# V products before transposes in the paired attention of a three-layer transformer kernel

## The chip, the cores and the metric

The kernel runs on one core of a Trainium2 chip. The metric is the device time of one execution in microseconds (us); three runs of the kernel before gave 1560.6 to 1562.7, median 1560.9. The core has five engines with a queue each: PE (TensorE: matmuls, and transposes as matmuls with the identity), DVE (VectorE), ACT (ScalarE), POOL (GpSimd) and SP (SyncE, which issues the DMAs). An engine works its queue in order; a wait at its head holds what stands behind it.

## The reference, cut to what matters

Three transformer layers on 256 tokens of width 1024. The change touches the attention of the first two: layer 0 has sparse attention over chosen keys and attention over a block, layer 1 has compressed, selected and windowed attention. Cut to the shape that matters, per head:

```
s = jnp.einsum('bqhd,bkhd->bhqk', q, k).astype(jnp.float32) * scale
p = masked_softmax(s, m).astype(v.dtype)
o = jnp.einsum('bhqk,bkhd->bqhd', p, v)
```

In layer 1 three such results are added with a gate on each:

```
o = gc[..., 0:1] * o_c + gc[..., 1:2] * o_s + gc[..., 2:3] * o_w
```

All other parts (projections, cross-attention to a memory, feed-forward, the third layer with its experts) are the same in both kernels.

## The kernel before, in words

The attention of a layer is cut into items. An item has two branches, each a head's 128 queries against 128 or 256 keys. In layer 0 there are 16 items of 128 + 256 = 384 score columns. In layer 1 there are 32, whose branches are the selected and the windowed attention of one head and one half of the queries: for the first half of the queries an item has 256 columns, for the second 512, and pairs of the two kinds alternate.

`attention` exists on PE (L2070), DVE (L1312) and ACT (L803), with `scale_probs` (L705) on POOL. Each runs through turns `t = 0, 2, 4, ...`, with two items at a time, up to `n + 6`. The order of the work is written out by hand in each engine's loop and tied together by semaphores:

- PE, turn t: the scores of items t and t+1 (L2082), after `item_masked` says that DVE is done with both score banks; then the transposes of the probabilities of items t-4 and t-3 (L2090), each after POOL's `prob_scaled` and after its transpose bank has been emptied (`turn_free`, L2025: the bank was last used two items back); then the V products of items t-6 and t-5 (L2097, L2105), after `emptied` (L2034) says that both transposes of that pair are copied.
- DVE, turn t: the reciprocal of the sums of item t-2 (L1320; in layer 1 times the gate, L1323), scale and mask and row minimum of item t (L1331); the same for t-1 and t+1; then the copy of the transposes of item t-4 from PSUM into `probt[0]` (L1340). In layer 0's first four turns the choice of the best keys (`best_keys`, L1648) follows. Where a head bank is complete, its low part (L1348) comes last, after ACT's high part.
- ACT, turn t: exp of items t and t+1 (L815), then the copy of the transposes of item t-3 into `probt[1]` (L825); where a head bank is complete, its high part (L829).
- POOL: multiplies the probabilities of one item after the other by its reciprocals (L713).

There are two score banks, two transpose banks (`TB`), two tiles `probt`, two tiles `masked` and four tiles `prob`. Three waits guard the reuse of tiles and matter here. The exp of item i writes into the `prob` tile of item i-4, so ACT waits for that item's transposes:

```
act.wait_ge(item_masked, g + 1)
if i >= 4:
    act.wait_ge(turned, run.batch + i - 3)
```

The copies into `probt` (L825, L1340) write over the transposes of item i-2, so they wait for its V product:

```
act.wait_ge(turned, run.batch + i + 1)
if i >= 2:
    act.wait_ge(pved, run.outs + i - 1)
```

And the mask of item i follows the reciprocal of item i-2 in DVE's queue, which waits for that item's exp (L1319).

The cross-attention to the memory has a function of its own (L2110), which is not touched. Behind the paired attention PE goes on with a product (`product`, L1998) whose weights are loaded and split ahead.

Of the kernel before, what the change touches and what calls it, by code (L numbers as in the profile page):

```python
# [39 lines left out]
P = 128  # L40
# [192 lines left out]
def build(nc, a, out):  # L233
    ctx = ExitStack()
    with ctx:
        def sb(name, shape, dt=F32):
            return ctx.enter_context(nc.sbuf_tensor("t_" + name, shape, dt))

        def sem(name):
            return ctx.enter_context(nc.semaphore(name))  # L240
# [22 lines left out]
        ident = sb("ident", [P, P])  # L263
# [52 lines left out]
        turned, turn_act, turn_dve = sem("turned"), sem("turn_emptied_act"), sem("turn_emptied_dve")  # L316
        scored, item_masked, exped = sem("scored"), sem("item_masked"), sem("exped")
        item_weighed, prob_scaled, pved = sem("item_weighed"), sem("prob_scaled"), sem("pved")
# [133 lines left out]
        def turn_bank(n):  # L452
            return (SCB if n in plan.turn_in_scores else TB)[n % 2]
# [1534 lines left out]
        def _(pe):  # L1988
            def mm3(dst, lhi, llo, rhi_, rlo_, start, stop):

                pe.matmul(dst, lhi, rhi_, start=start, stop=False)  # L1991
                pe.matmul(dst, lhi, rlo_, start=False, stop=False)  # L1992
                return pe.matmul(dst, llo, rhi_, start=False, stop=stop)  # L1993
# [31 lines left out]
            def turn_free(n):  # L2025

                if n >= 2:
                    if plan.turn_act[n - 1]:
                        pe.wait_ge(turn_act, plan.turn_act[n - 1])
                    if plan.turn_dve[n - 1]:  # L2030
                        pe.wait_ge(turn_dve, plan.turn_dve[n - 1])
                return turn_bank(n)

            def emptied(n):  # L2034

                pe.wait_ge(turn_act, plan.turn_act[n]) if plan.turn_act[n] else None
                pe.wait_ge(turn_dve, plan.turn_dve[n]) if plan.turn_dve[n] else None
# [32 lines left out]
            def attention(items, run):  # L2070

                n = run.n
                for t in range(0, n + 6, 2):
                    if t < n:
                        g = run.first + t
                        if t or run.first >= 2:
                            pe.wait_ge(item_masked, g)
                        for m in range(2):
                            for i in (t, t + 1):
                                it = items[i]  # L2080
                                b_ = it.branches[m]
                                ins = pe.matmul(SCB[(run.first + i) % 2][:, it.at[m]:it.at[m] + b_.nk], b_.q, b_.k, start=True, stop=True)  # L2082
                                if m == 1:
                                    ins.then_inc(scored, 1)
                    if 0 <= t - 4 < n:
                        for i in (t - 4, t - 3):
                            pe.wait_ge(prob_scaled, run.outs + i + 1)
                            bank = turn_free(run.batch + i)
                            for b in range(items[i].width // P):
                                ins = pe.transpose(bank[:, P * b:P * b + P], run.prob[(run.first + i) % 4][:, P * b:P * b + P], ident[:, :])  # L2090
                            ins.then_inc(turned, 1)
                    if 0 <= t - 6 < n:
                        two = (t - 6, t - 5)
                        emptied(run.batch + t - 4)
                        for i in two:
                            if items[i].first:
                                pe.matmul(items[i].branches[0].out, items[i].first[0], items[i].first[1], start=True, stop=False)  # L2097
                        for m in range(2):
                            blocks_ = len(items[two[0]].branches[m].v)
                            for b in range(blocks_):  # L2100
                                for i in two:
                                    it = items[i]
                                    b_ = it.branches[m]
                                    a_ = it.at[m] + P * b
                                    ins = pe.matmul(b_.out, b_.v[b], run.probt[i % 2][:, a_:a_ + P], start=b == 0 and not it.first,  # L2105
                                                    stop=b == blocks_ - 1 and (m == 1 or not it.first))
                                    if m == 1 and b == blocks_ - 1:
                                        ins.then_inc(pved, 1)

            def mem_attention(items, run, s_):  # L2110

                for t in range(8):
                    if t < 4:
                        it, g = items[t], run.first + t
                        if t % 2 == 0:
                            emptied(s_["mqturn"] + 1 + t // 2)
                        pe.wait_ge(exped, g - 1)
                        for m, b_ in enumerate(it.branches):
                            ins = pe.matmul(SCB[g % 2][:, it.at[m]:it.at[m] + b_.nk], b_.q, b_.k, start=True, stop=True)
                        ins.then_inc(scored, 1)  # L2120
                    if t == 1:
                        pe.wait_ge(slab_act, s_["mq"][1].done_act)
                        pe.wait_ge(slab_dve, s_["mq"][1].done_dve)
                        turns(s_["mqturn"] + 1, JOBSM[2:4], drain=False)
                    if 0 <= t - 3 < 4:
                        i = t - 3
                        pe.wait_ge(prob_scaled, run.outs + i + 1)
                        bank = turn_free(run.batch + i)
                        for b in range(4):
                            ins = pe.transpose(bank[:, P * b:P * b + P], run.prob[i][:, P * b:P * b + P], ident[:, :])  # L2130
                        ins.then_inc(turned, 1)
                    if 0 <= t - 4 < 4:
                        i = t - 4
                        emptied(run.batch + i + 1)
                        for m, b_ in enumerate(items[i].branches):
                            for b, v in enumerate(b_.v):
                                a_ = T * m + P * b
                                ins = pe.matmul(b_.out, v, run.probt[i % 2][:, a_:a_ + P], start=b == 0, stop=b == C - 1)
                        ins.then_inc(pved, 1)
# [69 lines left out]
            for l in range(2):  # L2209
                s = L[l]  # L2210
                if l == 0:
# [25 lines left out]
                    pe.wait_ge(slab_act, M[1]["kv"][-1].done_act)  # L2237
                    pe.wait_ge(slab_dve, M[1]["kv"][-1].done_dve)
                    attention(items0(), s["heads"])
                else:  # L2240
                    half_t(s["hturn"], 0, xsrc, flag("ff_added0"), 1)
# [19 lines left out]
                    for n in range(2):  # L2261
                        r = slice(DH * n, DH * n + DH)
                        for j in range(CMP_LEN):
                            ins = pe.matmul(SCB[n][0:DH, 0:75].rearrange("p (g n) -> p g n", g=5), CMPW[r, j, :],  # L2264
                                            KCVT[r, :, j:j + CMP_STRIDE * (N_CMP - 1) + 1:CMP_STRIDE], start=j == 0, stop=j == CMP_LEN - 1)
# [19 lines left out]
                    bank = turn_free(s["kcturn"])  # L2285
                    pe.transpose(bank[:, 0:P], KCN.rearrange("p a d -> p (a d)"), ident[:, :]).then_inc(turned, 1)
                    emptied(s["kcturn"] + 1)
                    for c in range(C):
                        if c:
                            pe.wait_ge(flag("cmp_read"), c)  # L2290
                        for h in range(16):
# [3 lines left out]
                            ins = pe.matmul(SCB[half_][:, at_:at_ + 32], feat[r, T * jq + P * c:T * jq + P * c + P],  # L2295
                                            KCT[r, 32 * g:32 * g + 32], start=True, stop=True)
# [3 lines left out]
                    for c in range(C):  # L2300
                        pe.wait_ge(flag("cmp_prob"), c + 1)
                        bank = turn_free(s["cmpturn"] + c)
                        for g in range(4):
                            ins = pe.transpose(bank[:, P * g:P * g + P], CP[c][:, P * g:P * g + P], ident[:, :])
                        ins.then_inc(turned, 1)
                    emptied(s["cmpturn"] + 2)
                    attention(items1(), s["heads"])
                product(s["out"], ahi, alo, ready=lambda i: pe.wait_ge(heads_lo, s["heads"].banks + 2 * i + 2),
                        between=lambda group:
# [59 lines left out]
            for b in range(2):  # L2369
                bank = turn_free(N["yturn"] + b)  # L2370
                for n in range(2):
                    ins = pe.matmul(bank[:, T * n:T * n + T], POOLW[:, 2 * b + n, :], POOLT[:, 2 * b + n, :], start=True, stop=True)
# [19 lines left out]
            for c in range(C):  # L2392
                for k in range(KC):
                    ins = mm3(SCB[1][:, 20 * c:20 * c + 20], bhi[:, k, P * c:P * c + P], blo[:, k, P * c:P * c + P],
                              rhi[:, k, :], rlo[:, k, :], k == 0, k == KC - 1)
# [93 lines left out]
            for n in range(N_RUN + 1):  # L2489
                g, i = n // PER_GRP, n % PER_GRP  # L2490
# [54 lines left out]
```

## Time and profile before

| | us |
|---|---|
| median of three runs | 1560.9 |
| lowest and highest | 1560.6, 1562.7 |
| the profiled execution | 1562.71 |
| its span, first to last instruction | 1560.8 |
| PE busy in the span | 1395.4 (89%) |
| DVE busy | 1070.6 (69%) |
| ACT busy | 746.4 (48%) |
| POOL busy | 87.9 (6%) |
| mean granted TensorE clock | 0.936 |

The profile is of one execution. Busy shares are means over stages with different limits, so a stage is read from its own stretch of the timeline. In the rows below a line of the timeline gives the start in us from the start of the span, the duration in us, the engine (PEld is PE's weight load), the line of the code, the operation, out<-in with the shapes, a count, and in brackets how long the engine stood idle before it and what ended that. The granted clock is a share of full speed: 1.00 is 2.4 GHz, 0.5 is 1.2 GHz.

### The profile page before, as it was taken

Reading aid. Unit: us, or ns where it says so; the run is one execution under the profiler, and the core shown is the slowest. Engines: PE = TensorE matmul, PEld = TensorE weight load, DVE = VectorE, ACT = ScalarE, POOL = GpSimd, SP = SyncE. Lnnn points to the kernel's source line nnn. Section 1 sums busy time; section 2 is a strip of 40 time slices with the busy share of each in tenths; the row PEclk is TensorE's granted clock in tenths of the full one; section 3 lists DMA queues with packets and bytes.
Section 4 is the critical chain, followed back from the end, with each engine's and each line's share of the span. In section 5 each row is a group of like instructions: output and inputs, shape, how many; then the busy total and the mean of one; then the engine's idle time right before and its main releaser. Section 6 shows DMA issues by size and latency. Waiting matters only on the chain.

```text
span 1560.8 us, 18380 instructions
## 1 busy us (share of the span) xinstructions
PE 1395.4 (89%) x6769; PEld 1152.0 (74%) x6769; DVE 1070.6 (69%) x1745; ACT 746.4 (48%) x925; POOL 87.9 (6%) x177
## 2 busy tenths in 40 slices
PE   6879697999989868888999988988879999999996
PEld 4767486788878755676888867876768787888884
DVE  4885776655556766585555558776568888979795
ACT  5344443444435216544444443463336767676673
POOL 0000301000000004301000000510000000000000
PEclk9999798999999767999999999999979999999997
DMA  6444033555654300042655545443539797989790
GB/s 227 157 137 147 1 107 105 180 188 183 192 163 152 124 14 2 20 156 69 201 189 188 188 128 167 156 162 124 216 134 372 264 355 282 355 285 356 282 356 29
DMA packets 123509, 277.62 MB, mean 178 GB/s; under 512 B 15382, under 2 KB 68780, under 8 KB 108076
## 3 DMA queue, kind: packets, MB, share of 16 engines
q1 hardware_dynamic: 121168, 275.99, 51.8%
q8 instruction: 46, 0.75, 0.2%
q10 hardware_dynamic: 2268, 0.65, 0.2%
q14 instruction: 27, 0.22, 0.0%
HBM read 275.57 MB, written 1.05 MB: 177 GB/s over the span
## 4 chain that ended last, share of the span: by engine, by line
PE 71%; DVE 17%; ACT 5%; issue 3%; DMA 2%; ACTq 0%; POOL 0%; DVEq 0%; SPq 0%
PE bank L1991 20%; PE bank L1993 19%; PE bank L1992 19%; DVE t_wlo L1174 2%; PE bank L2415 2%; DVE t_wlo L1185 2%; DMA t_raw<-in_ab_w_in 1%; ACT t_whi L766 1%; PE bank L2082 1%; PE bank L2264 1%; PE bank L2065 1%; PE bank L2105 1%; PE bank L2090 1%; DVE t_z L1331 1%; PE bank L2056 1%
## 5 line engine op out<-in xcount | busy, mean ns | idle before, releaser
L1174 DVE TENSOR_TENSOR t_wlo<-t_raw,t_whi 128x2048 fp32r<-128x2048 f32 (+3 forms) x144 | 315.9, 2203 | 147.3 <-ACT t_whi L753 145.1
L1991 PE MATMUL bank<-t_whi,t_ahi 128*128 128x512 f32 (+3 forms) x832 | 332.3, 399 | 32.1 <-DVE t_wlo L1174 13.9
L753 ACT ACTIVATE t_whi<-t_raw 128x2048 fp32r<-128x2048 f32 (+3 forms) x144 | 263.6, 1840 | 155.3 <-PE bank L1993 140.3
L1991 PE MATMUL bank<-t_whi,t_bhi 128*128 128x512 f32 (+1 forms) x800 | 314.3, 393 | 21.7 <-DVE t_z L1880 6.6
L1992 PE MATMUL bank<-t_wlo,t_ahi 128*128 128x512 f32 (+3 forms) x832 | 327.0, 393 | 0.0
L1993 PE MATMUL bank<-t_whi,t_alo 128*128 128x512 f32 (+3 forms) x832 | 326.2, 392 | 0.0
L1993 PE MATMUL bank<-t_whi,t_blo 128*128 128x512 f32 (+1 forms) x800 | 308.1, 385 | 0.0
L1992 PE MATMUL bank<-t_wlo,t_bhi 128*128 128x512 f32 (+1 forms) x800 | 307.9, 385 | 0.0
L1991 PEld LDWEIGHTS bank<-t_whi,t_ahi 128*128 128x128 f32 x832 | 160.3, 193 | 70.7 <-issue 29.1
L1991 PEld LDWEIGHTS bank<-t_whi,t_bhi 128*128 128x128 f32 x800 | 152.5, 191 | 53.5 <-issue 19.0
L1993 PEld LDWEIGHTS bank<-t_whi,t_alo 128*128 128x128 f32 x832 | 160.3, 193 | 32.6
L1992 PEld LDWEIGHTS bank<-t_wlo,t_ahi 128*128 128x128 f32 x832 | 160.7, 193 | 30.6
L1993 PEld LDWEIGHTS bank<-t_whi,t_blo 128*128 128x128 f32 x800 | 152.3, 190 | 30.4
L1992 PEld LDWEIGHTS bank<-t_wlo,t_bhi 128*128 128x128 f32 x800 | 152.6, 191 | 28.1
L1185 DVE TENSOR_TENSOR t_wlo<-t_raw,t_whi 128x2048 fp32r<-128x2048 f32 x51 | 116.2, 2287 | 26.3 <-ACT t_whi L766 26.0
L766 ACT ACTIVATE t_whi<-t_raw 128x2048 fp32r<-128x2048 f32 x51 | 97.9, 1919 | 40.4 <-PE bank L1993 40.3
L1185 DVE TENSOR_TENSOR t_wlo<-t_memo,t_whi 128x2048 fp32r<-128x2048 f32 x35 | 79.8, 2287 | 23.5 <-ACT t_whi L766 23.3
L766 ACT ACTIVATE t_whi<-t_memo 128x2048 fp32r<-128x2048 f32 x35 | 67.0, 1918 | 30.0 <-PE bank L1993 27.2
L1185 DVE TENSOR_TENSOR t_wlo<-t_feat,t_whi 128x2048 fp32r<-128x2048 f32 x34 | 77.6, 2286 | 4.9 <-ACT t_whi L766 4.6
L766 ACT ACTIVATE t_whi<-t_feat 128x2048 fp32r<-128x2048 f32 x34 | 65.2, 1919 | 24.9 <-PE bank L1993 24.8
L862 ACT ACTIVATE t_shared<-bank,t_half_scale 128x256 f32<-128x256 f32 x44 | 18.5, 470 | 76.7 <-PE bank L1993 73.5
L713 POOL TENSOR_TENSOR t_feat<-t_feat,t_item_inv 128x128 f32<-128x128 f32 (+1 forms) x64 | 30.8, 508 | 364.0 <-DVE t_item_inv L1323 363.9
(372 smaller groups left out, 1431.1 us busy)
## 6 DMA issues: line engine op xcount, KB each, us to landing
t_raw<-in_ffn_w_in SPq DMA_DIRECT2D x88, 512.0 KB, 4.7
t_raw<-in_ffn_w_out SPq DMA_DIRECT2D x22, 1024.0 KB, 4.9
t_raw<-in_w_in SPq DMA_DIRECT2D x18, 1024.0 KB, 5.1
t_raw<-in_exp_w_up SPq DMA_DIRECT2D x18, 1024.0 KB, 6.7
t_raw<-in_exp_w_down SPq DMA_DIRECT2D x18, 1024.0 KB, 6.8
t_raw<-in_exp_w_gate SPq DMA_DIRECT2D x15, 1024.0 KB, 7.2
t_memo<-in_exp_w_gate SPq DMA_DIRECT2D x13, 1024.0 KB, 7.3
t_feat<-in_exp_w_up SPq DMA_DIRECT2D x13, 1024.0 KB, 7.0
```

The costliest lines, as they stand in the source:

```text
L713: ins = pool.tensor_tensor(pn, pn, item_inv[:, 2 * t + n:2 * t + n + 1].broadcast_to([P, nk]), ALU.mult)
L753: act.activation(whi[slot][:, 0:n], raw[slot][:, 0:n], ACT.Copy).then_inc(hi_done, 1)
L766: act.activation(whi[u % RING][:, :], RAW[slot], ACT.Copy).then_inc(hi_done, 1)
L862: act.activation(silu[:, c, 0, :], TB[c][:, 0:FB], ACT.Tanh, scale=half_scale[:, c:c + 1]).then_inc(ff_tanh, 1)
L1174: dve.tensor_tensor(wlo[slot][:, 0:n], raw[slot][:, 0:n], whi[slot][:, 0:n].bitcast(F32), ALU.subtract).then_inc(lo_done, 1)
L1185: dve.tensor_tensor(wlo[u % RING][:, :], RAW[plan.raw_slot(u)], whi[u % RING][:, :].bitcast(F32), ALU.subtract).then_inc(lo_done, 1)
L1331: ins = dve.tensor_tensor_reduce(run.masked[g % 2][:, s_], SCB[g % 2][:, s_], b_.bias, -it.scale, -TAKEN, ALU.add, ALU.min, item_min[:, 2 ...
L1991: pe.matmul(dst, lhi, rhi_, start=start, stop=False)
L1992: pe.matmul(dst, lhi, rlo_, start=False, stop=False)
L1993: return pe.matmul(dst, llo, rhi_, start=False, stop=stop)
L2056: ins = pe.transpose(bank[:, T * n + P * c:T * n + P * c + P], src(c, 2 * b + n), ident[:, :])
L2415: ins = pe.matmul(y_bank(g, k // 4)[:, P * (k % 4):P * (k % 4) + P], x[:, c, k:D:KC], PICK[g % 2][:, c, :], start=c == 0, stop=c == 1)
```

## The change

In PE's `attention` loop the two blocks of a turn change places: the V products of items t-6 and t-5 now come before the transposes of items t-4 and t-3. All waits stay with their blocks. No other engine's loop changes.

```diff
                                 if m == 1:
                                     ins.then_inc(scored, 1)
-                    if 0 <= t - 4 < n:
-                        for i in (t - 4, t - 3):
-                            pe.wait_ge(prob_scaled, run.outs + i + 1)
-                            bank = turn_free(run.batch + i)
-                            for b in range(items[i].width // P):
-                                ins = pe.transpose(bank[:, P * b:P * b + P], run.prob[(run.first + i) % 4][:, P * b:P * b + P], ident[:, :])
-                            ins.then_inc(turned, 1)
                     if 0 <= t - 6 < n:
                         two = (t - 6, t - 5)
                         emptied(run.batch + t - 4)
...
                                     if m == 1 and b == blocks_ - 1:
                                         ins.then_inc(pved, 1)
+                    if 0 <= t - 4 < n:
+                        for i in (t - 4, t - 3):
+                            pe.wait_ge(prob_scaled, run.outs + i + 1)
+                            bank = turn_free(run.batch + i)
+                            for b in range(items[i].width // P):
+                                ins = pe.transpose(bank[:, P * b:P * b + P], run.prob[(run.first + i) % 4][:, P * b:P * b + P], ident[:, :])
+                            ins.then_inc(turned, 1)
```

PE's queue in layer 1, one narrow turn before the change: scores (L2082), transposes (L2090, the operand is `t_ident`), V products (L2097 and L2105, into the head banks). In brackets stand the semaphores that a row waits for.

```order
L2082 MATMUL bank<-t_feat 128x128 [waits item_masked]
L2082 MATMUL bank<-t_feat 128x128
L2082 MATMUL bank<-t_z,t_feat 128x128 x2
L2090 MATMUL bank<-t_ident,t_feat 128x128 [waits turn_emptied_dve,turn_emptied_act,prob_scaled]
L2090 MATMUL bank<-t_ident,t_feat 128x128
L2090 MATMUL bank<-t_ident,t_feat 128x128 [waits turn_emptied_dve,turn_emptied_act,prob_scaled]
L2090 MATMUL bank<-t_ident,t_feat 128x128
L2097 MATMUL bank<-t_shared,t_z 64x128 [waits turn_emptied_dve,turn_emptied_act]
L2097 MATMUL bank<-t_shared,t_z 64x128
L2105 MATMUL bank<-t_shared,t_z 64x128 x8
```

The same turn after the change; the V products are now lines 2090 and 2098, the transposes line 2107.

```order
L2082 MATMUL bank<-t_feat 128x128 [waits item_masked]
L2082 MATMUL bank<-t_feat 128x128
L2082 MATMUL bank<-t_z,t_feat 128x128 x2
L2090 MATMUL bank<-t_shared,t_z 64x128 [waits turn_emptied_dve,turn_emptied_act]
L2090 MATMUL bank<-t_shared,t_z 64x128
L2098 MATMUL bank<-t_shared,t_z 64x128 x8
L2107 MATMUL bank<-t_ident,t_feat 128x128 [waits turn_emptied_dve,turn_emptied_act,prob_scaled]
L2107 MATMUL bank<-t_ident,t_feat 128x128
L2107 MATMUL bank<-t_ident,t_feat 128x128 [waits turn_emptied_dve,turn_emptied_act,prob_scaled]
L2107 MATMUL bank<-t_ident,t_feat 128x128
```

The wait for both copies of the older pair (`turn_emptied_dve`, `turn_emptied_act`) moved from behind the four transposes to ahead of them.

ACT's queue in the same stretch of layer 1, a wide turn and the narrow one behind it, is the same in both kernels: two exps of two branches each, then the copy.

```order
L815 ACTIVATE t_feat,t_item_sum<-t_z,t_item_min 128x256 [waits turned,item_masked]
L815 ACTIVATE t_feat,t_item_sum<-t_z,t_item_min 128x256
L815 ACTIVATE t_feat,t_item_sum<-t_z,t_item_min 128x256 [waits turned,item_masked]
L815 ACTIVATE t_feat,t_item_sum<-t_z,t_item_min 128x256
L825 ACTIVATE t_shared<-bank 128x512 [waits pved,turned]
L815 ACTIVATE t_feat,t_item_sum<-t_z,t_item_min 128x128 [waits turned,item_masked]
L815 ACTIVATE t_feat,t_item_sum<-t_z,t_item_min 128x128
L815 ACTIVATE t_feat,t_item_sum<-t_z,t_item_min 128x128 [waits turned,item_masked]
L815 ACTIVATE t_feat,t_item_sum<-t_z,t_item_min 128x128
L825 ACTIVATE t_shared<-bank 128x256 [waits pved,turned]
```

Nothing moved on ACT, DVE, POOL or SP; `turned`, for which the exps wait, is now raised by the last group of PE's turn.

## Rows read from the trace of the kernel before

**Rows 1.** The page's part 4, the chain that ended last, by engine.

```profile
PE 71%; DVE 17%; ACT 5%; issue 3%; DMA 2%; ACTq 0%; POOL 0%; DVEq 0%; SPq 0%
```

**Rows 2.** Busy time by stretch, layer 1: us, busy (x count) of each engine, granted clock, DMA.

```profile
587.60:651.30 63.70, 51.83 (x480) 37.95 (x480) 37.12 (x211) 37.75 (x147) 30.82 (x64) 0.86 0.01 2
```

**Rows 3.** Timeline, layer 1: ACT's copies of wide transposes, first three and last.

```profile
601.45 0.58 ACT L825 ACTIVATE t_shared<-bank 128x512 f32<-128x512 f32 x1
...
607.67 0.57 ACT L825 ACTIVATE t_shared<-bank 128x512 f32<-128x512 f32 x1
...
614.69 0.57 ACT L825 ACTIVATE t_shared<-bank 128x512 f32<-128x512 f32 x1
...
642.92 0.57 ACT L825 ACTIVATE t_shared<-bank 128x512 f32<-128x512 f32 x1
```

**Rows 4.** Busy time by stretch, layer 0 (two) and layer 1 (two).

```profile
170.60:177.00 6.40, 3.72 (x26) 2.45 (x26) 6.06 (x28) 2.22 (x10) 1.88 (x5) 0.64 0.01 4
...
190.00:196.00 6.00, 4.21 (x47) 3.26 (x48) 1.80 (x3) 1.87 (x5) 1.12 (x3) 1.00 0.01 3
...
600.50:606.60 6.10, 5.64 (x63) 4.17 (x60) 4.37 (x26) 4.47 (x19) 3.69 (x8) 1.00 0.02 4
...
613.60:621.50 7.90, 7.24 (x60) 5.20 (x60) 4.33 (x28) 4.54 (x20) 3.90 (x9) 0.78 0.01 2
```

**Rows 5.** Timeline, layer 1: the pieces of the ring.

```profile
599.74 0.44 PE L2097 MATMUL bank<-t_shared,t_z 128*64 128x128 f32 x4
...
600.54 0.30 PEld L2082 LDWEIGHTS bank<-t_feat 64*128 64x128 f32 x4 [0.17 <-issue]
...
602.46 0.44 PE L2097 MATMUL bank<-t_shared,t_z 128*64 128x128 f32 x4
...
603.71 0.30 PEld L2082 LDWEIGHTS bank<-t_feat 64*128 64x128 f32 x4 [0.17 <-issue]
...
604.77 1.09 PE L2090 MATMUL bank<-t_ident,t_feat 128*128 128x128 f32 x8
...
605.68 0.51 ACT L815 ACTIVATE t_feat<-t_z,t_item_min 128x256 f32<-128x256 f32 x1 [1.39 <-DVE t_item_min L1331]
...
608.18 0.40 ACT L815 ACTIVATE t_feat<-t_z,t_item_min 128x128 f32<-128x128 f32 x1
...
608.34 0.41 PE L2090 MATMUL bank<-t_ident,t_feat 128*128 128x128 f32 x2 [0.33 <-issue]
...
609.64 0.19 ACT L815 ACTIVATION_READ_ACCUMULATOR t_feat<-t_z,t_item_min 128x1 f32 x1
...
623.82 1.04 PE L2105 MATMUL bank<-t_shared,t_z 128*64 128x128 f32 x16
...
625.00 0.38 ACT L825 ACTIVATE t_shared<-bank 128x256 f32<-128x256 f32 x1 [0.29 <-PE bank L2105]
```

**Rows 6.** Timeline, layer 1: DVE's copy and the transposes behind it.

```profile
606.77 0.69 DVE L1340 COPY t_shared<-bank 128x512 f32<-128x512 f32 x1 [0.16 <-PE bank L2105]
...
607.61 0.41 PE L2090 MATMUL bank<-t_ident,t_feat 128*128 128x128 f32 x2 [0.23 <-DVE t_shared L1340]
```

**Rows 7.** Timeline, layer 1: the wide exp behind a head bank.

```profile
627.58 0.51 ACT L815 ACTIVATE t_feat<-t_z,t_item_min 128x256 f32<-128x256 f32 x1 [1.71 <-DVE t_item_min L1331]
```

**Rows 8.** Timeline, layer 1: the first turn with a V product.

```profile
598.38 1.42 PE L2090 MATMUL bank<-t_ident,t_feat 128*128 128x128 f32 x8
...
599.47 0.51 ACT L815 ACTIVATE t_feat<-t_z,t_item_min 128x256 f32<-128x256 f32 x1 [1.75 <-PE bank L2090]
```

**Rows 9.** Timeline, layer 0: copy, V product and exps behind the best keys.

```profile
178.24 0.47 ACT L825 ACTIVATE t_feat<-bank 128x384 f32<-128x384 f32 x1
...
180.16 1.55 PE L2105 MATMUL bank<-t_feat,t_z 128*64 128x128 f32 x12
...
180.56 0.40 ACT L815 ACTIVATE t_z<-t_z,t_item_min 128x128 f32<-128x128 f32 x1 [1.37 <-DVE t_item_min L1331]
...
183.77 0.40 ACT L815 ACTIVATE t_z<-t_z,t_item_min 128x128 f32<-128x128 f32 x1 [0.97 <-DVE t_item_min L1331]
```

## The prediction

> **What bounds the kernel now.** I read the page's chain of waits first: TensorE (PE) carries 71% of the span [rows 1]. But the change moves instructions only in the paired attention of the two layers; layer 1's takes 63.7 us [rows 2]. What these stretches lose or win passes on whole, because the product that follows on PE starts directly behind the last V product.
>
> Then the timeline of layer 1. Its turns alternate between narrow pairs (items of 256 columns) and wide ones (512); two turns make a round. ACT's copies of the wide transposes mark the rounds: seven of them lie between 601.45 and 642.92, so six rounds in 41.47 us. Three are plain, as the 6.22 us from 601.45 to 607.67; three hold the split of a head bank on ACT and DVE (L829, L1348), as the 7.02 up to 614.69 [rows 3]. One plain round is longer, about 7.90, with a granted clock of 0.78 in its stretch where the first has 1.00 [rows 4]. PE is busy 5.64 of the 6.10 us of that first plain stretch.
>
> What to see: within a round PE, DVE, POOL and ACT work beside each other. PE transposes an old pair while DVE masks the new pair's scores. An exp must wait until the item four back is transposed, since it writes over that item's probabilities; today it hardly ever waits for that. The narrow exp at 608.18 starts right behind ACT's wide copy of 607.67; the wide exp at 605.68 was released by DVE's mask, not by PE [rows 3, 5].
>
> **The change, part by part.** Nothing is added or removed: no matmul, copy, DMA or wait. The queues of ACT, DVE, POOL and SP keep their order; on PE a V product now stands ahead of the transposes. Three things follow.
>
> *What it frees.* The copy of a transposed item waits for the V product two items back, whose tile it writes over. That product stood behind the transposes, so DVE's copy at 606.77 started only at its end, and the next narrow transposes at 607.61 waited for the copy. Now the product is done before the transposes start, and the chain can lose the copy's 0.69 us and the gap of 0.15 behind it once a round [rows 6].
>
> *What it puts in the way.* A V product needs both copies of its pair, and ACT's is queued behind the two exps of its turn. The transposes now stand behind that product, and the next exps wait for the transposes. That closes a ring: ACT's copy, V product, first item's transposes, two exps, ACT's copy. Before, the V product lay outside it, and so did the first of the two exps. Queued behind the waiting V product on PE are the transposes and the next scores; behind the waiting exp on ACT, the second exp and the copy. PE waits for ACT and ACT for PE, in turn.
>
> *The ring's length*, at a granted clock of 1.00. Narrow turn: wide copy's end at 608.24 to PE at 608.34, 0.10; wide V product, 602.46 until PE's next load at 603.71, 1.25; two transposes 0.41; from the end of a PE group at 624.86 to ACT at 625.00, 0.14; two narrow exps, 608.18 to the end of the last read at 609.83, 1.65; narrow copy 0.38. Sum 3.93. Wide turn: 0.10; narrow V product, 599.74 to 600.54, 0.80; four of eight transposes, half of 1.09, 0.55; 0.14; two wide exps, 605.68 to the copy at 607.67, 1.99; wide copy 0.58. Sum 4.16 [rows 3, 5]. A round takes 8.09. In a round with a head bank DVE's split delays the wide mask: from the narrow copy's end at 625.38 to the wide exp at 627.58 it was 2.20 [rows 5, 7], where the ring has 0.10 + 0.80 + 0.55 + 0.14 = 1.59; so 0.61 more, 8.70.
>
> Six rounds: 3 x 8.09 + 3 x 8.70 = 50.4 against 41.5, **+8.9 us**. Scores, masks, reciprocals and POOL's scaling are costed at nothing: PE issues the next scores behind the transposes while ACT is still in its exps, and of a round POOL is busy 3.69 us, DVE 4.37 [rows 4]. They would cost something only if the ring fell back to some 6 us.
>
> *Entry.* In the first turn with a V product the transposes started at 598.38 and the exp at 599.47 [rows 8]. Now the narrow product comes first, 0.80, or 1.55 at the low clock as layer 0's twelve matmuls at 180.16 [rows 9]; then half of the 1.42, and 0.14. Exp at 600.03 to 600.78, so 0.6 to 1.3; I take the middle, **+0.9**.
>
> *Layer 0.* Its items have 384 columns. In its first turns DVE, which also picks the best keys, sets the time (6.06 of 6.40 us busy [rows 4]) and covers the ring; without that cover each would pay as the later turns do. Then ACT's copy ends at 178.71; 0.10, 1.55, three transposes at 1.42 for eight 0.53, and 0.14 give an exp at 181.03 instead of 180.56. The next came 3.21 later, at 183.77 [rows 8, 9]; the ring needs 0.10 + 0.80 + 0.41 + 0.14, exps between the narrow and the wide ones 1.82, copy 0.47, in sum 3.74. So 0.5 and 0.5, **+1.0**, and the turn after that is set by a head bank in both orders. Ends: 0 if DVE still covers it, 2.0 if the second turn too lies at the low clock.
>
> *The last turns* have no exps, so the ring is open; product and transposes only swap places. Zero.
>
> *The clock.* No row shows this order, so I bound it. In layer 0's last turns, where PE works in short groups between ACT's copies, the granted clock was 1.00; in an earlier stretch, where PE stood waiting for DVE's keys, it was 0.64, so partly 1.2 GHz instead of 2.4 [rows 4]. The new turns, short groups between ACT's copies, look more like the former. Lower end: nothing. Upper end: the ring's PE parts, 1.25 + 0.41 + 0.80 + 0.55 = 3.01, grow as twelve matmuls do from 0.80 to 1.55, by 0.94 of themselves: 2.8 a round, 16.8 over six. I carry one low stretch, as before had one: 7.90 less 6.22, **+1.7**.
>
> The Trainium skill, page "TensorE: Matmul & The Clock Gate", section "A second HAM failure mode: psum-queue depth-cycling", says that a PE which pauses often between groups of matmuls can swing between its two clock levels. By that rule several of the six rounds would lie at 1.2 GHz. The stretch at 0.78 agrees; the first plain one, with such pauses too, stayed at 1.00.
>
> Sum: 8.9 + 0.9 + 1.0 + 1.7 = **+12.5 us**. The profiled execution took 1562.7 us, a span of 1560.8 and 1.9 around it, 1.8 above the median of the runs, 1560.9. On the profiled one the sum gives 1575.2, on the median **1573.4 us**.
>
> **The rivals.**
>
> *The clock falls for half of the rounds or more.* Three rounds at 2.8 in place of the one stretch: 1560.9 + 8.9 + 0.9 + 1.0 + 8.4 = 1580.1. All six, with the upper ends of entry and layer 0: 1560.9 + 8.9 + 1.3 + 2.0 + 16.8 = 1589.9. For it: PE now stands still in every turn. Against it: layer 0's last turns at 1.00. Chance 0.22.
>
> *No change.* DVE's masks set the pace anyway, as in layer 0's first turns, so that the transposes land before them. Then exps would have to start today 1.59 us behind the narrow copy and 1.90 behind the wide one (0.10 + 1.25 + 0.41 + 0.14). With a head bank the first is so (2.20), but the narrow exp at 608.18 stands directly behind the wide copy. Time 1560.9. Chance 0.05.
>
> *Faster.* The early V product frees the copies and nothing else becomes late: 0.69 + 0.15 leave the chain in six rounds, 5.0, and the head bank's extra 7.02 less 6.22 in three, 2.4, since its copies would lie beside the V products. 1560.9 less 7.4 gives 1553.5. It decides where the exps start 1.90 us or more behind the wide copy; the exp at 608.18 speaks against it. Chance 0.03.
>
> **How the numbers follow.** Forecast 0.70, clock 0.22, no change 0.05, faster 0.03. The range leaves out the last two and the upper half of the clock's case. Its low end drops the low stretch, the entry and half of layer 0 (1570.3) and takes 3 us off for shorter gaps in the ring: 1567. Its high end lies at four rounds of low clock: 1583. A measurement of this kernel tells 0.2%, 3.1 us, from no change: slower 0.92, within it 0.05, faster 0.03.
>
> **What would show it.** Right: in layer 1 the first exp of each turn waits for PE's transposes and the V products for ACT's copies; DVE's copies no longer wait for V products; ACT's wide copies lie 8.1 and 8.7 us apart; the attention takes some 75 us. Wrong: exps still released by DVE's masks, or rounds under 7.2 us; or rounds of 8 us while the total stands still, so that a later stretch takes the loss up. Granted clocks of 0.5 to 0.8 in several rounds would show the first rival.

## The result, and the profile after

The changed kernel takes 1574.05 us, the median of six runs (1573.03 to 1575.93). The kernel before took 1562.21 us in six runs beside them (1560.60 to 1563.78). The ratio is 1.0078, with a 95% interval of 1.0065 to 1.0091: slower by 12.2 us by the ratio (10.2 to 14.2); the medians differ by 11.8. The forecast was 1573.4 us, 12.5 more than before. The profiled execution of the changed kernel has a span of 1572.8 us, 12.0 more than before.

On the page the busy time of PE has not moved (1395.8 us after, 1395.4 before): the same work, with more idle time between. The page's chain of waits of the changed kernel shows it. ACT's share rose from 5% to 7% and issue's from 3% to 4% [rows 1], and ACT's exp (L815), which the page of before does not list in the chain, now has 1% of the span.

```profile
PE 70%; DVE 17%; ACT 7%; issue 4%; DMA 2%; ACTq 1%; POOL 0%; DVEq 0%; SPq 0%
PE bank L1991 20%; PE bank L1993 19%; PE bank L1992 19%; DVE t_wlo L1174 3%; PE bank L2415 2%; DVE t_wlo L1185 2%; DMA t_raw<-in_ab_w_in 1%; ACT t_whi L766 1%; ACT t_feat L815 1%; PE bank L2264 1%; PE bank L2098 1%; PE bank L2065 1%; ACT t_whi L753 1%; PE bank L2056 1%; DVE t_z L1331 1%
```

The windows of layer 1's attention of the changed kernel, cut at ACT's wide copies: first the whole, from the first score to the product behind it, then six rounds, then the last turns. The columns are the time, the busy time of each engine with its count of instructions, the granted clock, and the share and rate of the DMAs.

```profile
592.04:665.43 73.39, 52.89 (x480) 39.40 (x480) 39.14 (x211) 37.44 (x147) 30.90 (x64) 0.85 0.01 1
606.88:614.80 7.92, 5.51 (x60) 4.19 (x60) 4.88 (x26) 4.48 (x21) 3.88 (x9) 1.00 0.01 2
614.80:623.29 8.49, 5.58 (x60) 4.19 (x60) 5.03 (x26) 4.95 (x20) 3.57 (x9) 1.00 0.00 0
623.29:632.08 8.79, 7.08 (x60) 5.31 (x60) 4.72 (x30) 4.47 (x20) 4.15 (x9) 0.81 0.01 2
632.08:640.58 8.50, 5.58 (x60) 4.19 (x60) 5.03 (x26) 4.96 (x22) 3.57 (x9) 1.00 0.00 0
640.58:649.86 9.28, 7.08 (x60) 5.38 (x60) 4.80 (x30) 4.47 (x19) 4.14 (x9) 0.82 0.01 4
649.86:658.61 8.75, 6.36 (x52) 4.63 (x52) 4.84 (x23) 4.96 (x22) 3.58 (x9) 0.80 0.00 0
658.61:665.43 6.82, 5.04 (x64) 4.05 (x64) 1.48 (x4) 1.55 (x4) 2.21 (x4) 1.00 0.00 0
```

The stretch takes 73.4 us where it took 63.7 [rows 2]. A plain round at a granted clock of 1.00 takes 7.92 us instead of 6.22, one with a head bank 8.49 instead of 7.02 [rows 3]. Three of the six rounds have a granted clock of 0.80 to 0.82, where before one of the three plain rounds had 0.78 [rows 4].

One plain round of the changed kernel in the timeline, from wide copy to wide copy. In brackets is the idle time before a row and what ended it:

```profile
606.88 0.57 ACT L825 ACTIVATE t_shared<-bank 128x512 f32<-128x512 f32 x1
607.51 0.44 PE L2090 MATMUL bank<-t_shared,t_z 128*64 128x128 f32 x4 [1.62 <-ACT t_shared L825]
...
607.78 1.04 PE L2098 MATMUL bank<-t_shared,t_z 128*64 128x128 f32 x16
...
608.75 0.66 PE L2107 MATMUL bank<-t_ident,t_feat 128*128 128x128 f32 x4
609.23 0.42 DVE L1340 COPY t_shared<-bank 128x256 f32<-128x256 f32 x1 [1.14 <-PE bank L2107]
609.29 0.40 ACT L815 ACTIVATE t_feat<-t_z,t_item_min 128x128 f32<-128x128 f32 x1 [1.83 <-PE bank L2107]
...
610.85 0.36 ACT L825 ACTIVATE t_shared<-bank 128x256 f32<-128x256 f32 x1
...
611.26 0.44 PE L2090 MATMUL bank<-t_shared,t_z 128*64 128x128 f32 x4 [0.79 <-ACT t_shared L825]
...
612.07 1.09 PE L2107 MATMUL bank<-t_ident,t_feat 128*128 128x128 f32 x8
...
612.82 0.51 ACT L815 ACTIVATE t_feat<-t_z,t_item_min 128x256 f32<-128x256 f32 x1 [1.61 <-PE bank L2107]
...
614.80 0.57 ACT L825 ACTIVATE t_shared<-bank 128x512 f32<-128x512 f32 x1
```

This is the ring, and each of its waits stands in a bracket. The wide copy ends at 607.45 and releases the V product of 607.51, for which PE had stood 1.62 us. Behind it the transposes of 608.75 release the exp of 609.29, after 1.83 us without work on ACT. Behind the two exps comes the copy, which releases the next V product at 611.26, and so on to 614.80. Before, the narrow exp stood directly behind the wide copy, and the wide one was released by DVE [rows 3, 5]. DVE's copy, which was released by the end of a V product [rows 6], is now released by its own transposes: the change did free it. But at 609.23 it runs beside an exp that now starts late itself, so nothing is won by it.

The waits of the attention of layer 1, changed kernel (engine, what waits, for whom; us in total, times, the longest):

```profile
PEld bank L2090 <- ACT t_shared L825: 20.1, 16, 2.6
ACT t_feat L815 <- PE bank L2107: 20.1, 10, 2.9
ACT t_feat L815 <- DVE t_item_min L1331: 18.8, 6, 10.1
PE bank L2090 <- ACT t_shared L825: 14.8, 13, 2.4
DVE t_shared L1340 <- PE bank L2107: 13.9, 10, 2.5
```

And of the kernel before, in the same view:

```profile
ACT t_feat L815 <- DVE t_item_min L1331: 22.1, 8, 10.1
DVE t_shared L1340 <- PE bank L2105: 14.9, 12, 3.2
...
ACT t_feat L815 <- PE bank L2090: 2.6, 2, 1.7
...
PEld bank L2097 <- ACT t_shared L825: 1.1, 1, 1.1
```

ACT's exps wait 20.1 us for transposes, where it was 2.6. The weight loads of the V products wait 20.1 us for ACT's copies, where it was 1.1. The 10.1 us in both is the first exp of the attention, before any turn has run.

### The profile page after: what moved, and what is told of

It is laid out like the page before. It is cut to its first block, busy times and chain, and to the rows that moved or that the text cites. A ratio compares the mean times of both kernels' runs of the same rounds, so it can differ in the third digit from the quotient of the medians.

```text
span 1572.8 us, 18380 instructions
## 1 busy us (share of the span) xinstructions
PE 1395.8 (89%) x6769; PEld 1153.3 (73%) x6769; DVE 1073.1 (68%) x1745; ACT 745.9 (47%) x925; POOL 87.9 (6%) x177
## 4 chain that ended last, share of the span: by engine, by line
PE 70%; DVE 17%; ACT 7%; issue 4%; DMA 2%; ACTq 1%; POOL 0%; DVEq 0%; SPq 0%
PE bank L1991 20%; PE bank L1993 19%; PE bank L1992 19%; DVE t_wlo L1174 3%; PE bank L2415 2%; DVE t_wlo L1185 2%; DMA t_raw<-in_ab_w_in 1%; ACT t_whi L766 1%; ACT t_feat L815 1%; PE bank L2264 1%; PE bank L2098 1%; PE bank L2065 1%; ACT t_whi L753 1%; PE bank L2056 1%; DVE t_z L1331 1%
```

## The experiments

Ten kernels were run, each timed beside the kernel before. "Rounds" are again the times between ACT's wide copies in layer 1, six of them, and "the stretch" is layer 1's attention. Where an edit adds or drops lines, the line numbers behind it are off by one or by a few.

**Six tiles with the change.** The link of the ring that can be cut is the reuse of the `prob` tiles. With six tiles the exp of item i waits for the transposes of item i-6, a turn earlier. The extra tiles lie in memory that is not in use then. Layer 0's attention gets six as well, and POOL and PE count the tiles by the new number.

```diff
-        TILES1 = (tiles(feat, 0, 4), tiles(z, 5728, 2), tiles(shared, 512, 2))
+        TILES0 = (tiles(z, 4944, 4) + tiles(z, 8016, 2), tiles(z, 6992, 2), tiles(feat, 4096, 2))
+        TILES1 = (tiles(feat, 0, 4) + tiles(z, 6752, 1) + tiles(z, 8288, 1), tiles(z, 5728, 2), tiles(shared, 512, 2))
...
-                            if i >= 4:
-                                act.wait_ge(turned, run.batch + i - 3)
+                            if i >= 6:
+                                act.wait_ge(turned, run.batch + i - 5)
```

> The changed order (V products first) with six probability tiles instead of four, so that the exp of item i waits for the transposes of item i-6, which PE issued a turn earlier. Ring theory: the loss comes from the exps that wait for transposes behind the V product; with the longer guard the exps go back to waiting for DVE's masks, plain rounds fall from 7.92 to between 5.7 and 6.8 us, rounds with a head bank from 8.5 to between 7.0 and 7.8, and of the 11.8 us at least three quarters return: 0 to 3 us above the kernel before. Rival (the V product's own wait for ACT's copy holds PE's queue, whatever the exps wait for): rounds stay above 7.5 us and at least half of the loss stays, 6 to 12 us above. Rival (the clock): rounds shorten only where a low stretch goes away, 8 to 11 us above.

Measured: 1563.87 us, ratio 1.0013 (0.9999 to 1.0026). The rounds read 6.42, 7.13, 7.99, 7.13, 6.42 and 7.12; the third, a plain one, had a granted clock of 0.79, the others 1.00. In the timeline of the first round, the narrow exp starts directly behind ACT's copy again, and those that wait, wait for DVE's mask:

```profile
600.13 0.57 ACT L826 ACTIVATE t_shared<-bank 128x512 f32<-128x512 f32 x1
600.60 0.39 ACT L816 ACTIVATE t_feat<-t_z,t_item_min 128x128 f32<-128x128 f32 x1
...
601.67 0.40 ACT L816 ACTIVATE t_feat<-t_z,t_item_min 128x128 f32<-128x128 f32 x1 [0.20 <-DVE t_item_min L1332]
...
604.56 0.51 ACT L816 ACTIVATE t_z<-t_z,t_item_min 128x256 f32<-128x256 f32 x1 [1.49 <-DVE t_item_min L1332]
```

With the V products still first, all but some 2 us of the loss is gone (0 to 4 by the interval). So the loss lies in the exps' wait for the tiles, not in the order as such. The early V product brings no gain either: a plain round takes 6.42, not less than the 6.22 of before.

**Six tiles in the order of before**, the control: same edit, made to the kernel before.

> The order of before (transposes first) with the same six probability tiles: the control for the run above. Ring theory: before, the exps hardly waited for transposes (two times, 2.6 us in all, in layer 1's first turns), so the tiles alone give 0 to 1 us, no more: within 0.2% of before. If the guard had cost more than the trace shows, 2 us or more are gained here and that part of the run above is the tiles' own.

Measured: 1561.95 us, ratio 0.9994 (0.9984 to 1.0003), plain rounds 6.22 to 6.37 and those with a head bank 7.02. The tiles by themselves are worth nothing, so in the run above they only took the ring away.

**One layer alone.** The two blocks of a turn are put in one order or the other by a condition: `run.per == 4` is layer 0, `run.per == 8` layer 1.

```diff
+                    for step_ in ((products, transposes) if run.per == 4 else (transposes, products)):
+                        step_()
```

> V products first in layer 0 alone, layer 1 as before. Ring theory: only the turns behind the choice of the best keys lie open, +1.0 us (0 to 2), so within 0.2% of before. Rival (V first costs in every turn): 8 turns at the 0.8 us that a turn of layer 1 lost, +6 us.

Measured: 1563.19 us, ratio 1.0002 (0.9992 to 1.0012). In the profile layer 0's attention took 43.24 us against 42.58, layer 1's 63.51 against 63.68. By the interval layer 0 costs less than 1.9 us; the 1.0 of the prediction is under what a measurement can tell.

> V products first in layer 1 alone, layer 0 as before. Ring theory: rounds of 7.9 and 8.5 us as in the changed kernel and +10.5 us (9 to 12) against before. The two parts should add up to the 11.8 us of the whole change; if they fall short by 2 us or more, some of the loss sits outside the two attentions.

Measured: 1577.28 us, ratio 1.0091 (1.0077 to 1.0104), so 14.2 us by the ratio where 9 to 12 were expected: a miss. The first four rounds are nearly those of the whole change (7.91, 8.50, 9.02, 8.49 against 7.92, 8.49, 8.79, 8.50). What differs most is the end of the stretch, the last turns, where the granted clock fell to 0.65 and 0.50 (1.2 GHz):

```profile
655.34:662.15 6.81, 5.67 (x44) 4.36 (x44) 1.48 (x4) 0.96 (x5) 2.22 (x4) 0.65 0.00 0
662.15:665.13 2.98, 2.33 (x21) 2.00 (x21) 0.00 (x0) 0.59 (x1) 0.00 (x0) 0.50 0.02 5
```

These turns took 9.79 us, with the whole change 6.82 at a clock of 1.00. Layer 1 carries the loss, but the parts do not add up to the whole: the stretch took 77.2 us here and 73.4 there, though its code is the same, and 3.0 of the 3.8 lie in these turns. The two intervals overlap.

**Narrow turns alone, wide turns alone** (in layer 1; the conditions are `run.per == 8 and t % 4 == 0` and `run.per == 8 and t % 4 == 2`).

> V products first in layer 1's narrow turns alone (t divisible by 4), everything else as before. There the wide V product (1.25 us) lies between ACT's wide copy and the narrow exps, which today start directly behind that copy: the first narrow exp comes about 1.8 us behind the copy instead of at its end. In the wide turns the exps stay on DVE's mask and part of the loss is caught up there. Ring theory: rounds of 6.6 to 7.4 us plain and 7.8 to 8.6 with a head bank, +4 to +8 us in all. Rival (the ring must be closed in both turns to cost anything): +1 or less.

Measured: 1569.70 us, ratio 1.0034 (1.0020 to 1.0048); rounds 6.42, 8.50, 9.01, 8.50, 9.07 and 8.51. The total lies in the range. But the granted clock was 0.63 in the third round and 0.66 in the fifth, both plain, and 0.69 in the last turns, so only the first round shows a plain one at 1.00, and it is below the 6.6 that was expected.

> V products first in layer 1's wide turns alone (t = 2 modulo 4). There only the narrow V product (0.80 us) lies in between, and the wide exps start 1.39 us or more behind the narrow copy today, against the ring's 1.59: little is lost per turn. Ring theory: rounds up to 0.7 us longer, +1 to +4 us, less than in the narrow turns. If each turn paid for its V product alike, both halves would come out near +5.

Measured: 1566.56 us, ratio 1.0021 (1.0011 to 1.0031); rounds 6.85, 7.03, 6.86, 7.03, 7.13 and 7.03, clock 1.00 in all. The time is in the range, but the profile does not place it: the stretch took 63.66 us where before took 63.68, because its longer rounds stand against the low clock of before, and what was longer lies outside it (layer 0's attention, where the order is that of before, took 44.9 us for 42.6).

In a plain round at full clock the narrow turns cost 0.20 (6.42 less 6.22, one round) and the wide ones 0.63 (6.85), together 0.83; both at once cost 1.70. There the ring closes only with both. In a round with a head bank it is otherwise: the narrow turns alone cost 1.48 (8.50 less 7.02), as much as both, and the wide ones 0.01. The second round of the narrow turns shows why: from the wide copy's end to the narrow copy's are 3.74 us, as in the whole change; from there to the wide exp, past DVE's split, 2.19, which is longer than the 1.61 that the wide turn's V product asks for; then two exps 1.99 and the copy 0.57, in sum 8.49. So with a head bank the narrow turn pays in full, and the order in the wide turn adds nothing.

**The head bank's low part one turn later.** Before any change, DVE's split (L1348) stands ahead of the wide mask and makes a round 0.8 us longer [rows 3]. Here it comes one turn later (the last head bank's stays where it was), in the order of before:

```diff
-                    if t >= 6 and (t - 4) % per == 0:
-                        bank_ = (t - 4) // per
+                    for bank_ in [b_ for b_ in range(1, n // per + 1) if t == (4 + per * b_ + (2 if b_ < n // per else 0))]:
```

> The order of before, but DVE makes a head bank's low part (L1348) one turn later, behind the next pair's masks and copy, where ACT's high part is long done. No part of the V order: it tests what the head bank costs. If its cost is that DVE waits for ACT's copy and high part before it masks the wide pair, the rounds of 7.02 fall to 6.2 to 6.4: 3 x 0.7 us in layer 1 and about 1 in layer 0, -2 to -4 us. If the low part only moves to another place of the same chain: within 1 us of before.

Measured: 1556.23 us (1555.24 to 1558.02), ratio 0.9955 (0.9942 to 0.9968): faster than both kernels, and by more than expected. All six rounds read 6.21 to 6.33 at a granted clock of 1.00, so the stretch lost the head banks' 0.8 three times (2.4 us) and the low stretches too (3.0 us, by the third round and the last turns): 58.41 us against 63.68. No run shows why the low stretches went.

```profile
602.81:609.03 6.22, 5.71 (x61) 4.27 (x62) 4.69 (x30) 4.54 (x21) 3.84 (x8) 1.00 0.01 4
609.03:615.25 6.22, 5.66 (x61) 4.18 (x62) 4.41 (x26) 5.02 (x21) 3.84 (x8) 1.00 0.00 0
```

The first of these rounds is plain, the second has a head bank.

**The change with six tiles and the late low part**, to see whether the early V product gives something once nothing else is late:

> V products first, six probability tiles and the late low part together. Ring theory plus the head-bank reading: no exp waits for transposes and no mask for the split, so all six rounds are at 5.7 to 6.6 us, -1 to -4 us against before. If the early V product had a use of its own (copies that no longer wait for it), this run is 1 us or more faster than the late low part alone; if not, the two agree or this one is slower by up to 2 us, because a V product that waits for ACT's copy holds the transposes behind it.

Measured: 1557.12 us, ratio 0.9961 (0.9948 to 0.9974); all rounds 6.41 to 6.43. It does not: 6.42 against the 6.22 of the old order. The third round, which begins with the wide copy of 612.45, shows what sets the 6.42:

```profile
613.08 0.44 PE L2090 MATMUL bank<-t_shared,t_z 128*64 128x128 f32 x4 [0.91 <-ACT t_shared L826]
...
616.07 0.42 DVE L1332 CUSTOM_DVE_ANT_0 t_z<-bank,t_causal 128x256 f32<-128x256 f32 x1 [0.58 <-PE bank L2082]
616.88 0.51 ACT L816 ACTIVATE t_feat<-t_z,t_item_min 128x256 f32<-128x256 f32 x1 [1.49 <-DVE t_item_min L1332]
```

The wide copy releases the V product; behind it on PE come the transposes and then the next scores (614.91), for which DVE's mask waits; the exp waits for the mask, and the copy of 618.87 follows the exps. So the early V product also closes a second ring, through scores and masks. The prediction costed these at nothing unless the first ring fell back to some 6 us, and here it is gone.

**The change with the late low part**, four tiles as before. This isolates the term for the head bank:

> The change (V products first, four probability tiles) with the low part of a head bank one turn later on DVE. Nothing is left out. Theory (the ring sets the rounds, and the head bank's 0.6 us more comes only from DVE's split standing ahead of the wide mask): all six rounds at clock 1.00 read 7.9 us, those with a head bank too, and the exps wait for PE's transposes in every turn. Six rounds 47.4 against 37.4 with the late low part in the order of before, so 10 us slower than that one, plus about 1 each for entry and layer 0: 1567 to 1571, 0.3% to 0.6% slower than the kernel before. Rival (the change's loss is mostly the head bank's split meeting the new order): then with the split out of the way the rounds fall to 6.2 to 6.5 and the time is 1556 to 1559. Second rival (the clock): granted clocks under 0.9 in three or more rounds, 1572 to 1578.

Measured: 1569.33 us, ratio 1.0047 (1.0032 to 1.0062). The third round is plain and the fourth has a head bank:

```profile
619.95:627.87 7.92, 5.51 (x60) 4.19 (x60) 4.89 (x26) 4.48 (x21) 3.90 (x9) 1.00 0.01 2
627.87:635.78 7.91, 5.51 (x60) 4.20 (x60) 5.38 (x27) 4.94 (x20) 3.87 (x9) 1.00 0.00 0
635.78:643.98 8.20, 5.51 (x60) 4.20 (x60) 4.89 (x26) 4.47 (x20) 3.89 (x9) 1.00 0.01 4
643.98:652.58 8.60, 6.34 (x52) 4.47 (x52) 4.93 (x23) 4.94 (x21) 3.62 (x9) 0.80 0.00 0
```

Four rounds read 7.91 or 7.92, two of them with a head bank: the ring alone sets them. The last two are longer, the sixth at a clock of 0.80. In the fifth 0.29 us went between transposes and wide exp at a clock of 1.00, which stays unexplained. Against the late low part in the old order the change costs some 13 us (1569.33 less 1556.23 by the medians), no less than in the kernel that it was made to. By the ratios of the two runs (1.0047 and 0.9955) it is 14. So the loss does not need the head bank; and the ring is measured a second time.

**Six tiles and the late low part in the old order:**

> The order of before with six probability tiles and the low part of a head bank one turn later. Nothing is left out. Theory (in the order of before the exps do not wait for the tiles): no more than the late low part alone, rounds of 6.2 us, 1555 to 1557, 0.4% to 0.5% faster than the kernel before. Rival (with the split out of the way the tiles become the next bound): rounds under 6.1 and below 1554.

Measured: 1555.53 us (1555.05 to 1556.97), ratio 0.9957 (0.9943 to 0.9970), with rounds of 6.21 to 6.37. It cannot be told from the late low part alone; the tiles bind nothing in the old order.

## Why the prediction was right

It named the ring, and the ring is what the brackets show. Term by term, in us, by the two profiled executions:

| term | predicted | measured |
|---|---|---|
| plain round at clock 1.00 | 8.09 | 7.92 |
| round with a head bank | 8.70 | 8.49 |
| six rounds and clock | +10.6 (8.9 + 1.7) | +10.26 (51.73 - 41.47) |
| entry | +0.9 | +1.02 |
| last turns | 0 | -1.57 (6.82 - 8.39) |
| layer 0 | +1.0 | +1.10 (43.68 - 42.58) |
| rest of the span | 0 | +1.19 |
| sum | +12.5 | +12.0 |

*The ring's links.* From the narrow copy's end to the wide copy's end are 4.16 us, as predicted; that it fits to the hundredth is luck, since two links are off by 0.05 either way (the gap from ACT's copy to PE 0.05 and not 0.10, transposes to exp 0.75 and not 0.69). The narrow turn takes 3.76 where 3.93 was worked out. About half of the 0.17 is one link: two narrow exps had 1.65, read up to the end of their last accumulator read. But the copy starts 0.08 before that read is over, and 609.29 to 610.85 is 1.56. Most of the rest is the gap from ACT's copy to PE, 0.06 and not 0.10.

*The head bank.* Its extra is the wait of the wide exp for DVE, as the prediction had it. ACT in the changed kernel:

```profile
618.76 0.36 ACT L825 ACTIVATE t_shared<-bank 128x256 f32<-128x256 f32 x1
619.02 0.58 ACT L829 ACTIVATE t_ahi<-bank 128x512 fp32r<-128x512 f32 x1
621.31 0.51 ACT L815 ACTIVATE t_feat<-t_z,t_item_min 128x256 f32<-128x256 f32 x1 [1.71 <-DVE t_item_min L1331]
```

From the copy's end at 619.12 to 621.31 are 2.19 us (predicted 2.20), against 1.61 in a plain round: 0.58 more, predicted 0.61. With the split moved away the extra is gone, which shows its cause.

*The clock* was the step that was mis-sized, twice, in ways that partly cancel. Taking 7.92 and 8.49 off the six rounds leaves 2.5 us (0.87 + 1.36 + 0.26, and 0.01). Of the fifth round's 1.36, 0.29 stand between transposes and wide exp, where PE's matmuls ran at full pace, as in the fifth round of the change with the late low part at 1.00; so some 2.2 us are low clock, where one stretch of 1.7 was carried. (The 7.90 behind that 1.7 was the length of the window in [rows 4]; the round itself, 614.69 to 622.54, took 7.85.) Three rounds were partly low, not one. This is the count of rounds of the first rival, and its sign, several rounds at 0.5 to 0.8, was all but met, but not its price: at 0.80 to 0.82 only part of a round is low, and a round lost 0.3 to 1.1 us, not 2.8. The ring's own share of the six rounds was +7.8 (49.23 less 41.47) where 8.9 was worked out, so the table's 10.26 is near its 10.6 because the low clock made up for it. By rounds the granted clock went 1.00, 1.00, 0.81, 1.00, 0.82, 0.80, so partly at 1.2 GHz instead of 2.4, with PE idle in every turn. The Trainium skill, page "TensorE: Matmul & The Clock Gate", section "A second HAM failure mode: psum-queue depth-cycling", says that a PE which pauses often between groups of matmuls can swing between its two levels. The trace agrees for three rounds of six; but in the change with the late low part, with the same pauses, five of six rounds stayed at 1.00. And the last turns were not zero, because before had a low stretch there which the prediction overlooked. The window of those turns in the kernel before, and two V products in it on PE:

```profile
642.92:651.31 8.39, 6.21 (x64) 4.88 (x63) 1.48 (x4) 1.56 (x5) 2.22 (x4) 0.80 0.00 0
...
644.67 1.92 PE L2105 MATMUL bank<-t_shared,t_z 128*64 128x128 f32 x16
...
650.31 1.07 PE L2105 MATMUL bank<-t_shared,t_z 128*64 128x128 f32 x16
```

The first of the two took nearly double; in the changed kernel the same sixteen took 1.04 each time in the last turns. So the kernel before had two low stretches in the rounds and last turns of this attention, and the second was not there after the change. The old order with six tiles, whose clock was 1.00 in rounds and last turns, took 7.04 us for the same last turns, so some 1.35 of the 1.57 is clock. The other 0.2 comes with the order: at 1.00 the last turns took 6.82 or 6.83 with the V products first, 7.04 or 7.05 without. For rounds and last turns together the forecast was 10.6 where 8.7 was measured.

*Layer 0.* The attention of layer 0, before and after, from the first score to the product behind it:

```profile
152.99:195.57 42.58, 28.39 (x208) 19.45 (x208) 31.16 (x145) 20.72 (x76) 15.21 (x32) 0.72 0.03 8
...
153.67:197.35 43.68, 27.85 (x208) 19.17 (x208) 31.26 (x145) 20.69 (x76) 15.18 (x32) 0.77 0.03 9
```

The first of ACT's three exps concerned in the kernel before, and all three in the changed one:

```profile
176.47 0.40 ACT L815 ACTIVATE t_z<-t_z,t_item_min 128x128 f32<-128x128 f32 x1 [4.18 <-DVE t_item_min L1331]
...
177.15 0.40 ACT L815 ACTIVATE t_z<-t_z,t_item_min 128x128 f32<-128x128 f32 x1 [4.19 <-DVE t_item_min L1331]
...
181.92 0.40 ACT L815 ACTIVATE t_z<-t_z,t_item_min 128x128 f32<-128x128 f32 x1 [2.06 <-PE bank L2107]
...
185.65 0.40 ACT L815 ACTIVATE t_z<-t_z,t_item_min 128x128 f32<-128x128 f32 x1 [1.50 <-PE bank L2107]
```

In the changed kernel the first is still released by DVE, the next two by PE: the cover of the best keys ended where the prediction said. The turns take 4.77 and 3.73 us, before 4.09 (from 176.47) and 3.21 [rows 9]; predicted were 0.5 more for the first, which took 0.68 more, and 3.74 for the second.

*The rest of the span* was costed at nothing and has +1.2. The start and the way from layer 0 to layer 1 took 0.7 and 2.6 us more, and what follows layer 1 took 2.1 less. Part of the latter is again the clock: in the 108.7 us behind layer 1's attention it was 0.97 on average where it had been 0.95, and PE did 502 matmuls in place of 493. In the twelve profiles the time from layer 0's first score to layer 1's lay between 431.8 and 438.4 us (before 434.6, the changed kernel 438.4). Layer 0 alone, whose code is that of the changed kernel up to layer 1's attention, took 435.0, 3.4 less. So shifts of that size come without the change too, and the 2.6 us cannot be put down to it. So the total agrees with the forecast to a microsecond partly by luck: ring, entry and layer 0 are each right to some 15%, and 1.9 us too much in rounds and last turns met 1.2 us that no step had.

*The rivals.* No change falls with the exps' brackets, which name PE. Faster falls too: the early V product did free the copies, but even without the ring, and without the head bank, rounds take 6.42 and not less than 6.22.

What stays open is why the granted clock falls in one kernel and not in its neighbour. Alone in layer 1 the same order cost 14.2 us and with layer 0 12.2; the profiles put most of the difference into the last turns (0.65 and 0.50 against 1.00), but no run controlled the clock.

## What to carry to other kernels

When two blocks of an engine's loop change places, follow the waits that guard the reuse of tiles as well as those that carry data. Here no product was given another operand, yet a copy, a product and an exp on two engines closed to a ring through four tiles. Add up the links of such a ring from rows of the old trace, first start to next start on each engine, and compare the sum with the pace of today; it gave the new pace within 2.5%. A freed instruction is worth something only where it stood in what sets that pace: here one split on DVE, moved one turn later, was worth 0.45%, though in the profile 3.0 us of that are low clock that went with it, and the early V product gave nothing.

## What was not expected of the hardware

Low stretches of the clock came and went between kernels whose rounds are nearly the same. Six tiles in the order of before ran all of its six rounds at 1.00 with plain rounds of 6.22 to 6.37, where the kernel before, with plain rounds of 6.22 to 6.34 otherwise, fell to 0.78 in one. The narrow turns alone fell to 0.63 in a whole round of 9.01 us, with PE busy 8.20 of them:

```profile
617.71:626.72 9.01, 8.20 (x60) 6.18 (x60) 4.10 (x25) 4.46 (x19) 3.73 (x8) 0.63 0.01 2
```

The same 60 matmuls took 5.51 us at 1.00 in the plain rounds of the change. Such stretches are worth 1 to 4 us in this attention, up to a third of what the change cost. Where layer 1's code is the same, they mostly fell in the same rounds: the two profiles with before's code in layer 1 (before and layer 0 alone) have 0.78 in the third round and 0.80 in the last turns, and the two with the change's code (the change and layer 1 alone) have 0.80 to 0.82 in the third, fifth and sixth; only the last turns of the latter pair differ. Each profile is of one execution.
